# A transformer-like encoder layer on one core: front sums on VectorE with earlier row loads, and the attention mixture by halves of the keys

### What does this kernel compute?

```
u  = RMSNorm(x)
[q | k | v | b | c | h] = u @ W_in
attn = DiffAttention(q, k, v) + relative bias   (4 heads; per head two softmaxes p0, p1; a = p0 - lam * p1; a @ v)
conv = b * conv3_centred(c * h)
x  = x + concat(attn, conv) @ W_out
x  = x + SwiGLU(RMSNorm(x))
out = RMSNorm(x)
```

### What does the change do?

Four things are changed.

1. The first blocks are scaled and split in halves of two of their four rows of tiles, and TensorE's first plain product waits for each half instead of a whole block.
2. The sums of the first half, those of the four pieces and the three lo parts at the turn go from GpSimd to VectorE: `sum_u` behind the first plain tiles, `sum_piece` in steps 2, 4, 6 and 8, `split_next` for all seven k. GpSimd keeps the loads, roots and stores of the pieces. The order of splits before step 0 is changed, and `convolve` stands behind `make_c_22` instead of behind `make_u_2`.
3. Rows 2, 4 and 6 of the second half are loaded in the odd step ahead of the one that squares them.
4. GpSimd makes the mixture in two halves of 1024 keys, each scaled and added in turn, and `mixed_ready` rises for each; groups q = 0 and q = 2 wait for their half, and unit 3 of `add_bias` waits for the mixture of two tiles before, whose `exp_1` it overwrites. The mixture of the last tile is made by VectorE (`mix_last`).

The core of the diff (leading blanks cut):

```diff
         if s + 2 < N_STEPS:
             load_pair(s + 4)
-        if s < 8 and s % 2 == 0:
-            load_row(s)
+        if s == 0:
+            load_row(0)
...
             store_pieces(s, 0, 2)
             store_pieces(s, 2, 3)
+        if s < 7 and s % 2:
+            load_row(s + 1)
...
-    pool.wait_ge(u_ready, 4)
-    pool.wait_ge(sumsq_ready, 8)
-    nc.gpsimd.tensor_tensor(t1, b12, b11, ALU.subtract).then_inc(u_summed, 1)
-    pool.wait_ge(u_summed, 1)
-    nc.gpsimd.tensor_tensor(t2, b22, t1, ALU.subtract).then_inc(u_summed, 1)
-    pool.wait_ge(u_summed, 2)
-    nc.gpsimd.tensor_tensor(t4, b21, t2, ALU.subtract).then_inc(u_summed, 1)
-    nc.gpsimd.tensor_tensor(t3, b22, b12, ALU.subtract).then_inc(u_summed, 1)
...
-        pool.wait_ge(block_stored, 48 * (i + 1))
-        done = 4 + 4 * i
-        nc.gpsimd.tensor_tensor(p11, p12, p11, ALU.subtract).then_inc(u_summed, 1)
...
-        pool.wait_ge(u_summed, done + 4)
+        pool.wait_ge(u_summed, 4 + 4 * i + 4)
         for k, sum_of_u in ((3, p11), (2, p12), (1, p22), (5, p21)):
...
+    def mix(n, slot_0, slot_1):
...
+        pool.wait_ge(ratio_ready, n + 1)
+        pool.wait_ge(recip_ready, n + 1)
+        for half in range(2):
+            keys = slice(half * HALF, (half + 1) * HALF)
+            nc.gpsimd.tensor_scalar(exp_1[:, slot_1, keys], exp_1[:, slot_1, keys], recip_1[:, slot_1:slot_1 + 1],
+                                    ratio[:, slot_1:slot_1 + 1], ALU.mult, ALU.mult).then_inc(scaled, 1)
+            pool.wait_ge(scaled, 2 * n + half + 1)
+            nc.gpsimd.tensor_tensor(exp_0[:, slot_0, keys], exp_0[:, slot_0, keys], exp_1[:, slot_1, keys],
+                                    ALU.add).then_inc(mixed_ready, 1)
...
+            if not isinstance(h, int) or n < 16 * HEADS - 1:
+                mix(n, slot_0, slot_1)
...
     keep_plain(0, 2)
     keep_plain(0, 3)
     split_sum(0)
+    split_sum(1)
     keep_plain(1, 0)
-    split_sum(1)
+    for k in range(3):
+        split_pair(0, k)
+    split_sum(2)
     keep_plain(1, 1)
-    split_sum(2)
-    split_sum(3)
-    for k in range(4):
+    for k in range(3, 6):
         split_pair(0, k)
     keep_plain(1, 2)
-    split_pair(0, 4)
-    split_pair(0, 5)
+    split_sum(3)
     keep_plain(1, 3)
     split_pair(0, 6)
...
+    def sum_u(n):
+        b11, b21, b12, b22 = (u_raw[b][kh][:, :, :] for b in range(2) for kh in range(2))
+        t1, t2, t3, t4 = (u_sum[k][:, :, :] for k in (3, 1, 2, 5))
+        if n == 0:
+            dve.wait_ge(u_ready, 6)
+            dve.wait_ge(sumsq_ready, 8)
+            nc.vector.tensor_tensor(t1, b12, b11, ALU.subtract).then_inc(u_summed, 1)
+        elif n == 1:
+            dve.wait_ge(u_summed, 1)
+            nc.vector.tensor_tensor(t2, b22, t1, ALU.subtract).then_inc(u_summed, 1)
+        elif n == 2:
+            nc.vector.tensor_tensor(t3, b22, b12, ALU.subtract).then_inc(u_summed, 1)
+        else:
+            dve.wait_ge(u_summed, 2)
+            nc.vector.tensor_tensor(t4, b21, t2, ALU.subtract).then_inc(u_summed, 1)
...
+    def sum_piece(i):
+        dve.wait_ge(block_stored, 48 * (i + 1))
+        p11, p21, p12, p22 = (piece[:, b, 4 * kh:4 * kh + 4] for b in range(2) for kh in range(2))
...
             split_pair(s + 1, 0)
             sum_pair(s + 1, 1)
         make_u_2(s)
-        convolve(s)
         if later:
             split_pair(s + 1, 1)
         if s == TURN:
-            split_next(6)
+            split_next(5)
         make_u_3(s)
         if later:
             split_pair(s + 1, 2)
         make_c_22(s)
+        if s == TURN:
+            split_next(6)
+        convolve(s)
+        if s < 9 and s and s % 2 == 0:
+            sum_piece(s // 2 - 1)
         if later:
...
         gate_out(s, 0)
+        if s == TURN - 1:
+            split_next(1)
         make_c_21(s)
...
         keep_lo(s, 2, 3)
+        if s == TURN - 1:
+            split_next(3)
         make_c_12(s)
...
-    scale_x(0, 0)
+    scale_x(0, 0, (0, 1))
+    scale_x(0, 0, (2, 3))
     split_plain(0)
-    scale_x(0, 1)
-    split_block(0)
-    split_block(1)
+    split_half_block(0)
+    split_half_block(1)
+    scale_x(0, 1, (0, 1))
+    scale_x(0, 1, (2, 3))
+    split_half_block(2)
+    split_half_block(3)
     split_plain(1)
...
     scale_x(1, 1)
     split_block(2)
+    split_block(3)
     keep_plain(0, 2)
-    split_block(3)
+    for n in range(4):
+        sum_u(n)
     keep_plain(0, 3)
     sum_pair(0, 0)
+    split_sum(0)
     sum_pair(0, 1)
-    split_sum(0)
     keep_plain(1, 0)
     split_sum(1)
+    for k in range(3):
+        split_pair(0, k)
     keep_plain(1, 1)
     split_sum(2)
-    split_sum(3)
-    for k in range(4):
+    for k in range(3, 6):
         split_pair(0, k)
     keep_plain(1, 2)
-    split_pair(0, 4)
-    split_pair(0, 5)
+    split_sum(3)
     keep_plain(1, 3)
     split_pair(0, 6)
...
         dve.wait_ge(scores_ready, 64 * h + 4 * t + unit + 1)
+        if unit == 3 and exists(h, t, -2):
+            dve.wait_ge(mixed_ready, 32 * h + 2 * t - 2)
...
+    def mix_last(tile, slot):
...
+        nc.vector.tensor_tensor(factor, factor, ratio[:, slot:slot + 1], ALU.mult).then_inc(scaled, 1)
+        dve.wait_ge(scaled, 2 * n + 1)
+        for half in range(2):
+            keys = slice(half * HALF, (half + 1) * HALF)
+            nc.vector.scalar_tensor_tensor(exp_0[:, tile % 4, keys], exp_1[:, slot, keys], factor, exp_0[:, tile % 4, keys],
+                                           ALU.mult, ALU.add).then_inc(mixed_ready, 1)
...
                 dve.wait_ge(exp_ready, 32 * h + 2 * t)
                 nc.vector.reciprocal(recip_1[:, slot:slot + 1], exp_sum[:, 1, tb:tb + 1]).then_inc(recip_ready, 1)
+                if isinstance(h, int) and 16 * h + t == 16 * HEADS:
+                    mix_last(tb, slot)
...
         if s == TURN:
-            if k % 2:
-                pe.wait_ge(u_lo_pool, k // 2 + 1)
-            else:
-                pe.wait_ge(u_lo_ready, 8 + k // 2 + 1)
+            pe.wait_ge(u_lo_ready, 10 + k + 1)
...
-        if q == 0 and tile is not None:
-            pe.wait_ge(mixed_ready, 16 * h + tile + 1)
+        if q % 2 == 0 and tile is not None:
+            pe.wait_ge(mixed_ready, 32 * h + 2 * tile + q // 2 + 1)
```

More of the change, by code:

```diff
@@ L1081, in _ @@
             split_plain(0)
-            split_block(0)
-            split_block(1)
+            for n in range(4):
+                split_half_block(n)
             split_plain(1)
@@ L1255, in _ @@
             act.wait_ge(bias_added, 2 + 64 * HEADS)
-            act.wait_ge(mixed_ready, 16 * HEADS)
+            act.wait_ge(mixed_ready, 32 * HEADS)
             act.wait_ge(group_turned, len_groups)
@@ L1420, in mean, with scale_x @@
                                         ALU.mult, ALU.add).then_inc(mean_ready, 1)
-            def scale_x(b, kh):
+            def scale_x(b, kh, kts=range(4)):
                 dve.wait_ge(r_ready, 4 * b + 4)
                 dve.wait_ge(x_loaded[b][kh], 16)
-                for kt in range(4):
+                for kt in kts:
                     rows = u_raw[b][kh][:, kt]
@@ L1429, in scale_x @@
                 last.then_inc(u_ready, 1)
+            def sum_u(n):
[16 more added lines that the diff above has]
+                p11, p21, p12, p22 = (piece[:, b, 4 * kh:4 * kh + 4] for b in range(2) for kh in range(2))
+                done = 4 + 4 * i
+                nc.vector.tensor_tensor(p11, p12, p11, ALU.subtract).then_inc(u_summed, 1)
+                dve.wait_ge(u_summed, done + 1)
+                nc.vector.tensor_tensor(p12, p22, p12, ALU.subtract).then_inc(u_summed, 1)
+                dve.wait_ge(u_summed, done + 2)
+                nc.vector.tensor_tensor(p22, p22, p11, ALU.subtract).then_inc(u_summed, 1)
+                dve.wait_ge(u_summed, done + 3)
+                nc.vector.tensor_tensor(p21, p21, p22, ALU.subtract).then_inc(u_summed, 1)
             def scale_piece(i):
@@ L2195, in plain_product @@
                 for kt in range(KT):
-                    if tile == 0 and kt % 4 == 0:
-                        pe.wait_ge(u_lo_ready, 2 * b + kt // 4 + 1)
+                    if tile == 0 and kt % 4 == 0 and b:
+                        pe.wait_ge(u_lo_ready, 4 + kt // 4 + 1)
+                    if tile == 0 and kt % 2 == 0 and not b:
+                        pe.wait_ge(u_lo_ready, kt // 2 + 1)
                     for n, (w, u) in enumerate(((0, 0), (0, 1), (1, 0))):
```

72 lines of the change are left out of this document (32 added, 40 removed).

### What does the profiler show before the change?

One profiled execution on the slowest core, in us unless ns is written; L12 is line 12 of the kernel. 1 busy time (PEld: TensorE's weight loads), 2 busy tenths in 40 slices (PEclk: granted clock), 3 DMA queues, 4 the chain that ended last, 5 costly groups with the idle time before them and its releaser, 6 DMA issues. The chain is left out here.

```text
span 2620.1 us, 33065 instructions
## 1 busy us (share of the span) xinstructions
PE 2526.0 (96%) x11656; PEld 2066.2 (79%) x11656; DVE 1817.2 (69%) x2734; ACT 1116.8 (43%) x1598; POOL 588.9 (22%) x390
## 2 busy tenths in 40 slices
PE   7899899989999999999999999999999999999998
PEld 5778788857777777778888888887888888888887
DVE  6889866678878878854467676778667675446555
ACT  4433432267767767742243333343333332332224
POOL 3223200067777777730000000000000000000002
PEclk9999999999999999999999999999999999999999
DMA  6554642223121321046775233354333326645335
GB/s 248 171 186 161 220 157 85 81 64 80 49 60 45 73 55 34 25 149 201 228 234 164 84 116 104 98 176 139 105 95 116 100 88 243 235 172 185 129 117 201
DMA packets 242705, 345.40 MB, mean 132 GB/s; under 512 B 15232, under 2 KB 150912, under 8 KB 237600
## 3 DMA queue, kind: packets, MB, share of 16 engines
q1 hardware_dynamic: 237808, 327.08, 39.0%
q0 software_dynamic: 3968, 15.73, 1.6%
q10 hardware_dynamic: 816, 1.12, 0.1%
HBM read 234.30 MB, written 109.58 MB: 131 GB/s over the span
## 5 line engine op out<-in xcount | busy, mean ns | idle before, releaser
L2398 PE MATMUL banks<-z_hi,w_hi 128*128 128x512 f32 x1116 | 435.3, 390 | 3.0 <-issue 2.3
L2398 PE MATMUL banks<-z_hi,w_lo 128*128 128x512 f32 x1116 | 434.7, 390 | 0.0
L2398 PE MATMUL banks<-z_lo,w_hi 128*128 128x512 f32 x1116 | 434.7, 390 | 0.0
L904 POOL TENSOR_TENSOR exp<-exp,exp 128x2048 f32<-128x2048 f32 x64 | 295.8, 4622 | 5.3
L931 POOL TENSOR_TENSOR y_rstd<-y_mean,neg_half 128x1 f32<-128x1 f32 x16 | 14.2, 892 | 1230.4 <-DVE y_mean L2100 1209.0
L1125 ACT ACTIVATE exp<-exp,neg_max 128x2048 f32<-128x2048 f32 x128 | 257.3, 2010 | 34.7 <-DVE neg_max L1705 33.5
L2230 PE MATMUL projected<-u_hi,pair_w_hi 128*128 128x512 f32 x616 | 244.1, 396 | 22.2 <-DVE u_f L1497 8.5
L1229 ACT ACTIVATE w_hi<-w_sum 128x512 fp32r<-128x512 f32 x176 | 110.9, 632 | 326.8 <-PE banks L2398 319.8
L2398 PEld LDWEIGHTS banks<-z_hi,w_hi 128*128 128x128 f32 x1116 | 209.8, 188 | 47.9 <-issue 3.7
L2398 PEld LDWEIGHTS banks<-z_hi,w_lo 128*128 128x128 f32 x1116 | 209.9, 188 | 43.6
L2398 PEld LDWEIGHTS banks<-z_lo,w_hi 128*128 128x128 f32 x1116 | 210.0, 188 | 43.5
(11 more groups left out here) (230 smaller groups left out, 4978.8 us busy)
## 6 DMA issues: line engine op xcount, KB each, us to landing
hid_raw<-hidden_blocks SPq DMA_DIRECT2D x77, 512.0 KB, 3.5
pair_raw<-in_w_in SPq DMA_DIRECT2D x24, 1024.0 KB, 6.1
gate_raw<-in_w_gate SPq DMA_DIRECT2D x44, 512.0 KB, 5.0
up_raw<-in_w_up SPq DMA_DIRECT2D x44, 512.0 KB, 6.0
hidden_blocks<-hid_odd SPq DMA_DIRECT2D x21, 1024.0 KB, 5.1
down_raw<-in_w_down SPq DMA_DIRECT2D x33, 512.0 KB, 4.6
hidden_blocks<-hid_odd SPq DMA_DIRECT2D x47, 256.0 KB, 2.0
projected_t<-hi_out SPq DMA_DIRECT2D x36, 256.0 KB, 2.8
```

What stands on the lines that cost most here:

```text
L904: nc.gpsimd.tensor_tensor(exp_0[:, slot_0], exp_0[:, slot_0], exp_1[:, slot_1], ALU.add).then_inc(mixed_ready, 1)
L2398: last = nc.tensor.matmul(c_bank[BANK_OF[k]], w_slot[k][w][:, kt], block[z][:, kt], start=(kt == 0 and t == 0 and k < 4), stop=(kt == 3 an ...
```

### How fast was the old version?

| | |
|---|---|
| median of 3 runs | 2619.3 us (2617.95 to 2619.44) |
| profiled execution | 2621.92 us |
| its span, first to last instruction | 2620.1 us |
| PE busy | 2526.0 us, 96% of the span |
| DVE, ACT, POOL busy | 69%, 43%, 22% |
| mean granted TensorE clock | 0.992 of full speed |

### Faster or slower?

Change in run time: -1.3%.

The changed kernel takes **2585.8 us** (median of 4 runs, 2585.3 to 2587.4) against 2619.4 for the kernel before on the same chip (2618.0 to 2619.5): a ratio of 0.9866, with a 95% interval of 0.9854 to 0.9877. The forecast was 2582, the range 2570 to 2599. The profiled execution took 2587.41 us with a span of 2585.6, so the spans differ by 34.5 us where the prediction's sum was 37.1.

The account below looks back on a forecast made before the run. TensorE was taken as the bound, busy 96% of the span, so only its stalls and the slow matmuls behind them could be regained. Gains 11.5 + 5.4 + 8.2 + 4.0 + 5.0 + 3.0 = 37.1 us gave 2582 us, range 2570 to 2599.

Parts of the forecast that it names:

- Part 1: Up to the end of step 0: halved first blocks and sums on VectorE remove stall and slow clock; gain 11.5 us.
- The late row: Step 0: the first row, queued behind step 2's weights, lands late and delays make_c_22; 1.7 us charged in all.
- Part 2: Steps 1 to 8: earlier rows, convolution and GpSimd sums moved, less new waits; gain 5.4 us (2 to 8).
- the 5.4 us of step 2: Step 2: the row landing a step early removes a 3.9 us stall and 1.5 us of slow clock.
- The two costs: Steps 4 and 7: convolve and sum_piece ahead of gate_out make PE wait for bank 0; 1.0 and 1.2 us.
- The roots: Steps 5 and 7: GpSimd's stores, load and roots end slightly after PE wants them; 0.5 us charged for both.
- Part 3: The turn, steps 9 and 10: VectorE doing all splits removes the first stall, 4.8 us remain; gain 8.2 us (3 to 13).
- the 0.7 for split 6: Step 10 at the turn: PE stands 0.7 us for split 6 after standing 2.7 at product 5.
- Part 4: The attention: mixture halves give 4.0 us at the first tile and 5.0 later; the last tile on VectorE gives 3.0.
- The rival in which the attention gives nothing back: Attention: the 0.6 us waits become waits for VectorE's maxima, only the first tile gains; 2587 to 2590 us, chance 0.15.
- The last tile: End of attention: two VectorE passes of 1.29 us replace 6.7 us on GpSimd, tile 63 follows at once; gain 3 us.
- The rule weighed: Piece stores: VectorE work on the shared port would hold back GpSimd's DMA descriptors, 2.7 us a piece, 6 us on the sum.

Follow-up runs that it names:

- row_first: Changed kernel with row 0's load in step 0 issued ahead of the 1 MB weights load instead of behind it: 2583.8 us.
- row_old: Changed kernel with rows 2, 4 and 6 loaded again in the even step, behind the load of the weights: 2587.1 us.
- conv_back: Changed kernel with the convolution behind make_u_2 again, the sums of a piece staying behind make_c_22: 2583.7 us.
- last_late: Changed kernel with the last tile's mixture still on VectorE, but behind the splits of groups 0 and 1 of tile 62: 2583.9 us.
- turn_pool: Changed kernel with GpSimd splitting blocks 1, 3 and 5 at the turn again, in the order of the kernel before: 2593.5 us.
- pool_last: Changed kernel with the last tile's mixture made by GpSimd again, still in two halves: 2582.9 us.
- three repairs: Changed kernel with `pool_last`, `conv_back` and `row_first` together in one kernel: 2579.0 us, ratio 0.9837 to the kernel before.
- one_pool: Changed kernel with one of the four sums of the first half (b22 - b12) back on GpSimd, beside VectorE's other three: 2585.2 us.

### Why was the prediction right, and where it was not?

- **Part 1 (11.5 forecast, 11.7 measured).** Each time held: first plain product at 18.92 (forecast 19.1), step 0 at 68.44, straight behind the plain tiles (68.6), the sums at 46.57 to 55.6 (46.7 to 55.9). The late row cost a wait of 1.36 us, and step 0 took 1.8 us above 19.05 in all (forecast 1.7), at clock 1.00; `row_first` shows that it was the row.
- **Part 2 (5.4 and 6.5).** The total held, partly by luck, as the reasons did not all hold. The step that failed is the one that gave the 5.4 us of step 2 to the move of `load_row`. `row_old` shows that the move, with all else changed, is worth some 1.5 us, at the end of step 4, and that step 2's stall stays away without it, as GpSimd's sums no longer hold up VectorE and with it the issue of the row. The two costs were right in place and size (1.0 forecast, 0.80 measured; 1.2 and 1.17); `conv_back` shows that they were needless, as PE no longer waits for `make_u_3` either way. The roots cost nothing (0.5 forecast).
- **Part 3 (8.2 and 7.4).** One stall of 2.71 us on product 5 (forecast 2.7). Step 10 took 24.89 us, so 3.1 us more went to the slow matmuls behind the stall, where 1.4 was forecast; the 0.7 for split 6 did not come behind them (in `last_late`, at the higher clock, PE stood 0.37 us before product 6). The two errors partly cancel. `turn_pool` confirms the term.
- **Part 4.** First tile 3.6 (forecast 4.0) and steady tiles 5.4 (5.0). The rival in which the attention gives nothing back fails: waits for VectorE grew by less than those for GpSimd fell. Over the same tiles (550 to 1090 us after, 579.6 to 1124.6 before) PE's waits for `half_min` went from 4.3 to 8.1 us, those for `a_t_lo` from 0.5 to 1.5, and those for the mixture from 8.7 to nothing. GpSimd had room: 1.21 + 2.40 us a half, 7.2 a tile, 444 of 544.5 us busy (82%).
- **The last tile (3 forecast, -1.2 measured).** This is the miss behind the difference between 37.1 and 34.5: it costs 4.2 us of the sum, and the other parts with the untouched rest give 1.6 back. The prediction saw that VectorE's passes delay the splits of tile 62, and said that "tile 63 then follows at once". But PE takes its groups in order over two banks: tile 62's last two groups wait for the delayed splits, and tile 63 stands behind them. The mixture was there at 1102.3, PE came to it at 1106.34, 7.0 us after the reciprocal, as before (1133.91 to 1140.94). The wait had only changed its name (PE's waits in the stretch add up to 6.1 us, before 5.9), and the clock was lower for longer (0.76). `pool_last` gives 2.7 us back.
- **The rule weighed.** Four stores of a piece in an even step took 2.93 us each time after the change, where the profile before shows 2.94 to 3.31. VectorE ran passes over two operands in SBUF beside them, and no store got longer, so the 6 us that the prediction names for this did not come:

```profile
123.74 2.93 POOL L862 DMA_DIRECT2D u_blocks<-piece  x4 [14.94 <-DVE piece L1447]
```

```profile
123.97 0.68 DVE L1511 SCALAR_TENSOR_TENSOR pair_w_lo<-pair_raw,pair_w_hi 128x512 fp32r<-128x512 f32 x1
```

  The Trainium skill (page "SBUF — State Buffer", section "SBUF: two separate sides") states the rule for VectorE operations in a 2-port perf mode. The prediction applied it to VectorE's two-operand passes, and for these the trace does not bear it out.

### What carries over to other kernels?

Look for a slow engine's work beside a fast engine's, not only in front of it: an addition that takes 4 to 6 us where it takes 0.7 to 2.3 elsewhere has waited for the neighbour's instruction to end, and what is late behind it (a store, and on the same queue a load) can look like a fault of the load. When an instruction is put into a queue ahead of older work, follow the older work to the engine that waits for it: the last tile came no sooner, as its consumer takes tiles in order. And a new cost that is counted small, as the two waits for bank 0, is worth asking whether it must be there: three repairs of 1.8 to 2.7 us each made another 0.3%.

### What was not expected of the hardware?

- **A waiting GpSimd does not always come first.** In `one_pool` its sum had been waiting since 41.38 when VectorE's first pass ended, and VectorE's second pass, which begins at 43.41, still went ahead: 8.80 us for a sum of 4.6. In `turn_pool` it was the other way round. GpSimd's third split waits from 276.63 for a VectorE pass that ends at 277.86 and is done at 282.34, 4.5 us later, and VectorE's next pass, of 0.68 us, waits for it:

```profile
276.63 5.71 POOL L870 TENSOR_TENSOR u_lo<-u_lo,u_hi 128x2048 fp32r<-128x2048 f32 x1 [6.44 <-ACT u_hi L966]
275.58 2.28 DVE L1489 TENSOR_TENSOR u_lo<-u_lo,u_hi 128x2048 fp32r<-128x2048 f32 x1
277.78 5.11 DVE L1519 SCALAR_TENSOR_TENSOR pair_w_lo<-pair_raw,pair_w_hi 128x512 fp32r<-128x512 f32 x1
```

  What decides who goes first, no run here shows.
- **The same stall does not always lower the clock.** Behind the 2.7 to 2.9 us at product 5 of step 10 the granted clock from 270 to 300 us was 0.89 after the change and 1.00 in `last_late`, with the same code in the front. The second matmul after the stall took 0.63 us in the one, at the lower of the two levels, and 0.40 in the other:

```profile
281.62 0.77 PE L2285 MATMUL projected<-u_hi,pair_w_hi 128*128 128x512 f32 x1 [2.71 <-DVE u_f L1522]
282.18 0.63 PE L2285 MATMUL projected<-u_lo,pair_w_hi 128*128 128x512 f32 x1
```

```profile
280.77 0.47 PE L2285 MATMUL projected<-u_hi,pair_w_hi 128*128 128x512 f32 x1 [2.82 <-DVE u_f L1522]
281.08 0.40 PE L2285 MATMUL projected<-u_lo,pair_w_hi 128*128 128x512 f32 x1
```

Step 10 took 24.89 us in the one and 22.80 in the other. So a "low clock behind a stall", as the prediction charges it, is a term that differs between executions, here by some 2 us, and a difference of 1 to 2 us between two profiles must be looked for there first.
